# Half a of layer 1: sliding-window projections and attention placed ahead of the delta rule

**Profiler page.** One profiled execution on the slowest core, in us unless ns is written; L12 is line 12 of the kernel. 1 busy time (PEld: TensorE's weight loads), 2 busy tenths in 40 slices (PEclk: granted clock), 3 DMA queues, 4 the chain that ended last, 5 costly groups with the idle time before them and its releaser, 6 DMA issues.

```text
span 2643.9 us, 49449 instructions
## 1 busy us (share of the span) xinstructions
PE 2579.3 (98%) x21576; PEld 2260.9 (86%) x21576; DVE 1408.4 (53%) x2134; ACT 1018.9 (39%) x1524; POOL 301.5 (11%) x303
## 2 busy tenths in 40 slices
PE   8998899999999999999999999999999999999998
PEld 6678898777778777899999999987867889999998
DVE  5757676545465664465554354366456345433434
ACT  4334255433254452444233243344343234422323
POOL 0210003100000020141200020132101002000001
PEclk9999999999999999999999999999999999999999
DMA  5213122222332343222233334322254333333332
GB/s 171 73 50 115 41 65 66 73 65 73 103 105 78 107 139 88 84 69 73 74 91 92 91 95 138 88 73 80 73 176 136 96 96 118 91 89 96 89 96 81
DMA packets 428863, 244.31 MB, mean 92 GB/s; under 512 B 11814, under 2 KB 420893, under 8 KB 428128
## 3 DMA queue, kind: packets, MB, share of 16 engines
q1 hardware_dynamic: 428648, 241.15, 31.7%
HBM read 220.85 MB, written 21.10 MB: 92 GB/s over the span
## 4 chain that ended last, share of the span: by engine, by line
PE 80%; DVE 3%; ACT 2%; issue 1%; DMA 1%; POOL 0%; SPq 0%; DVEq 0%; ACTq 0%; POOLq 0%
PE ps L610 71%; PE ps L1292 1%; PE ps L1849 1%; PE ps L2605 1%; PE ps L2621 1%; PE ps L2620 1%; PE ps L2624 1%; PE ps L1833 1%; PE ps L1822 0%; DVE w_lo L532 0%; ACT w_hi L526 0%; DMA ds_states<-state_dn 0%; ACT window_a_scores L1923 0%; PE ps L2788 0%; PE ps L2600 0%
## 5 line engine op out<-in xcount | busy, mean ns | idle before, releaser
L526 ACT ACTIVATE w_hi<-w_raw 128x1024 fp32r<-128x1024 f32 x384 | 406.3, 1059 | 1152.2 <-PE ps L610 1148.8
L610 PE MATMUL ps<-act_hi,w_hi 128*128 128x260 f32 (+1 forms) x2688 | 746.1, 332 | 10.9 <-DVE w_lo L532 8.8
L610 PE MATMUL ps<-act_hi,w_lo 128*128 128x260 f32 (+1 forms) x2688 | 720.0, 322 | 0.0
L610 PE MATMUL ps<-act_lo,w_hi 128*128 128x260 f32 (+1 forms) x2688 | 718.2, 322 | 0.0
L532 DVE TENSOR_TENSOR w_lo<-w_raw,w_hi 128x1024 fp32r<-128x1024 f32 x384 | 477.9, 1244 | 164.1 <-ACT w_hi L526 163.8
L610 PEld LDWEIGHTS ps<-act_hi,w_hi 128*128 128x128 f32 x2688 | 448.2, 190 | 67.8 <-issue 15.2
L610 PEld LDWEIGHTS ps<-act_hi,w_lo 128*128 128x128 f32 x2688 | 448.0, 190 | 41.1
L610 PEld LDWEIGHTS ps<-act_lo,w_hi 128*128 128x128 f32 x2688 | 448.5, 190 | 35.9 <-issue 1.0
L842 DVE TENSOR_TENSOR x<-x,ps 128x512 f32<-128x512 f32 (+1 forms) x160 | 110.5, 691 | 296.2 <-PE ps L610 295.8
L610 PE MATMUL ps<-op_hi_b,w_hi 128*128 128x260 f32 x1280 | 260.8, 285 | 1.1 <-DVE w_lo L532 1.1
L610 PE MATMUL ps<-op_hi_a,w_hi 128*128 128x512 f32 x640 | 261.3, 408 | 0.3 <-DVE op_lo_a L819 0.3
(11 more groups left out here) (583 smaller groups left out, 2524.3 us busy)
## 6 DMA issues: line engine op xcount, KB each, us to landing
w_raw<-mlp_w_up SPq DMA_DIRECT2D x128, 512.0 KB, 4.1
w_raw<-mlp_w_down SPq DMA_DIRECT2D x128, 512.0 KB, 3.8
w_raw<-gla_w_in SPq DMA_DIRECT2D x48, 512.0 KB, 3.8
w_raw<-even_w_in SPq DMA_DIRECT2D x44, 512.0 KB, 3.8
w_raw<-even_w_out SPq DMA_DIRECT2D x16, 512.0 KB, 4.1
w_raw<-gla_w_out SPq DMA_DIRECT2D x16, 512.0 KB, 3.9
x_store_b<-x SPq DMA_DIRECT2D x2, 2080.0 KB, 10.2
x<-x_store_b SPq DMA_DIRECT2D x2, 2080.0 KB, 9.0
```

Of the source, the lines that this page charges most:

```text
L526: c.nc.scalar.activation(c.w_hi[:, slot], c.w_raw[:, slot], ACT.Copy).then_inc(c.hi_done, 1)
L610: last = t.matmul(c.ps[:, bank + i, 0:half.width], w[:, slot, k, :], x[:, k, half.cols(i)], start=(k == 0 and n == 0), stop=(k == KT - 1 a ...
```

**Timings so far.**

| | before |
|---|---|
| median of 3 timed runs | 2647.42 us (2647.22 to 2652.25) |
| span of the profiled execution, first to last instruction | 2643.9 us |
| PE busy (matmul) | 2579.3 us, 98% of the span |
| PEld busy (weight load) | 2260.9 us, 86% |
| DVE busy (VectorE) | 1408.4 us, 53% |
| ACT busy (ScalarE) | 1018.9 us, 39% |
| POOL busy (GpSimd) | 301.5 us, 11% |
| mean granted TensorE clock, as a share of full speed | 0.992 |
| share of the chain that ended last: PE | 80%, of it 71% on the dense products of L610 |

**Reference program.**

```python
def even_mixer(h, start, S0, conv_buf, k_past, v_past, w_in, conv_w, a_log, dt_bias, dn_norm, sinks, w_out):
    proj = h @ w_in                                    # 1024 -> 2824
    qkv, z, a, b, q_sw, k_sw, v_sw = _split(proj, [...])
    conv, new_buf = causal_conv(qkv, conv_buf, conv_w) # width 4, then silu
    qd, kd, vd = _split(silu(conv), [DN_QK, DN_QK, DN_V])
    qd, kd = l2norm(qd) * DN_DK ** -0.5, l2norm(kd)
    g = -exp(a_log) * softplus(a + dt_bias)
    o_dn, S = gated_delta_chunked(qd, kd, vd, g, sigmoid(b), S0)     # 4 heads, 128 x 128 state
    o_dn = rmsnorm(o_dn, dn_norm) * silu(z)
    o_sw, new_k, new_v = swa_attention(q_sw, k_sw, v_sw, ...)        # 8 query heads, 2 kv heads, window 128
    return concatenate([o_dn, o_sw], -1) @ w_out, S, new_buf, new_k, new_v
# per layer: x = x + mix;  x = x + square(relu(rmsnorm(x) @ w_up)) @ w_down
```

**Change tried.** Half a's six window tiles (four of queries, keys, values) are projected first, ahead of the twelve convolution tiles; half b keeps its order. The phase order of half a becomes window, gates, delta rule, finish. Window a's scratch now lies in slots T_K to T_V of half b's projections, which half b's convolution tiles write only when window a is over; gates a and delta a get slots T_SK and T_SV of half a as spare places. The squares of half b's first norm go to a buffer of their own (slots T_Z of half b) and no longer through the buffer that the convolution uses, so ScalarE's wait for the convolution goes. The paces of half a's gates, delta rule and window attention are longer. Waits follow the new order.

```diff
@@ -150,6 +150,7 @@
     c.norm_weight, c.norm_lowers, c.norm_half = [], [], []
+    c.window_tiles, c.gate_tiles, c.keys_end = {}, {}, {}
 
@@ -167,15 +168,24 @@
         if layer == 0:
+            def window_tiles():
+                for t in range(4):
+                    tile(half, 0, "proj", t, cols_view(even, E_Q + t * P), slot=T_SQ + t, norm=norm, scale=HD ** -0.5)
+                tile(half, 0, "proj", 0, cols_view(even, E_K), slot=T_SK, norm=norm)
+                tile(half, 0, "proj", 0, cols_view(even, E_V), slot=T_SV, norm=norm)
+                c.window_tiles[half.name] = n["g"]
+            if half is FIRST:
+                window_tiles()
             for slot, t0 in ((T_Q, 0), (T_K, 4), (T_V, 8)):
...
                          silu=(slot, slot + 4) if t == 3 else ())
+                if slot == T_K:
+                    c.keys_end[half.name] = n["g"]
             tile(half, 0, "proj", 0, cols_view(even, E_A, 2 * HEADS), slot=T_AB, norm=norm)
-            for t in range(4):
-                tile(half, 0, "proj", t, cols_view(even, E_Q + t * P), slot=T_SQ + t, norm=norm, scale=HD ** -0.5)
-            tile(half, 0, "proj", 0, cols_view(even, E_K), slot=T_SK, norm=norm)
-            tile(half, 0, "proj", 0, cols_view(even, E_V), slot=T_SV, norm=norm)
+            c.gate_tiles[half.name] = n["g"]
+            if half is SECOND:
+                window_tiles()
             for t in range(4):
@@ -395,7 +405,8 @@
     c.prompt_in = [c.sem(f"prompt_in{k}") for k in range(KT)]
-    c.first_squares = c.at("first_squares", [P, KT, FIRST.n], c.slot_at["a"](16))
+    c.first_squares = c.at("first_squares", [P, KT, FIRST.n], c.slot_at["a"](0))
+    c.early_sq = c.at("early_squares", [P, 2, SECOND.n], c.slot_at["b"](T_Z))
     (c.consts, c.turned, c.placed, c.gated) = map(c.sem, ("consts", "rows_turned", "rows_placed", "gates_made"))
@@ -655,6 +666,10 @@
 
+def squares_buffer(c, norm):
+    return c.early_sq if norm == c.early else c.h
+
+
 def scale_buffer(c, norm):
@@ -663,7 +678,7 @@
         act.wait_ge(c.added, KT * norm + k - 1)
-    c.nc.scalar.activation(c.h[:, k % 2, 0:n], x, ACT.Square).then_inc(c.squared, 1)
+    c.nc.scalar.activation(squares_buffer(c, norm)[:, k % 2, 0:n], x, ACT.Square).then_inc(c.squared, 1)
     if c.norm_lowers[norm] >= 0 and norm != c.early:
@@ -711,7 +726,6 @@
                 act.wait_ge(c.rows_b.S.sem, c.rows_b.S.end(0))
-                act.wait_ge(c.conved, c.conved_at[item.g])
                 nth = c.early_squares[item.g]
@@ -749,7 +763,7 @@
         pool.wait_ge(c.squared, KT * norm + k + 1)
-        sq = c.h[:, k % 2, 0:n]
+        sq = squares_buffer(c, norm)[:, k % 2, 0:n]
         if k == 0:
@@ -846,6 +860,8 @@
     elif tile.kind == "conv":
+        if tile.t == 0 and half is SECOND:
+            c.window["a"].over(dve)
         if tile.t:
@@ -1021,7 +1037,7 @@
         self.G = Turn(c.marks("gate_by_gpsimd", "mask0 mask1 " + " ".join(f"s{i}" for i in range(8))), turn)
-        self.paces = [2] * 7 if half is FIRST else [8, 6, 6, 4, 8, 4, 6, 4, 4]
+        self.paces = [2, 2, 4, 4, 2, 6, 2] if half is FIRST else [8, 6, 6, 4, 8, 4, 6, 4, 4]
 
@@ -1032,6 +1048,10 @@
 
+    def before(self, eng):
+        c = self.c
+        (c.window["a"] if self.half is FIRST else c.finish[0, "a"]).over(eng)
+
     def sync(self, sp):
@@ -1043,15 +1063,12 @@
         c, g, half = self.c, self.c.nc.gpsimd, self.half
-        if half is FIRST:
-            pool.wait_ge(c.rows_b.S.sem, c.rows_b.S.end(0))
-        else:
-            c.finish[0, "a"].over(pool)
+        self.before(pool)
         chunk_mask(c, pool, self.mask, half, 4, self.G)
...
             pool.wait_ge(*self.V.at("low"))
-        pool.wait_ge(c.silued, c.silued_at[c.first["proj", 0, half.name] + 7])
+        pool.wait_ge(c.silued, c.silued_at[c.keys_end[half.name] - 1])
         for group in range(2):
@@ -1063,15 +1080,12 @@
         c, t, half = self.c, self.c.nc.tensor, self.half
-        if half is SECOND:
-            c.finish[0, "a"].over(pe)
+        self.before(pe)
         yield
...
                 pe.wait_ge(*self.V.at("u3"))
-            elif half is FIRST:
-                pe.wait_ge(c.rows_b.S.sem, c.rows_b.S.end(0))
             pe.wait_ge(*self.G.at(f"s{HEADS * group + HEADS - 1}"))
@@ -1108,9 +1122,8 @@
         c, a, half = self.c, self.c.nc.scalar.activation, self.half
-        if half is SECOND:
-            c.finish[0, "a"].over(act)
-        else:
+        self.before(act)
+        if half is FIRST:
             act.wait_ge(c.gates_in, 48)
@@ -1138,14 +1151,12 @@
         y, t1, gs = self.y, self.t1, c.gates
-        if half is SECOND:
-            c.finish[0, "a"].over(dve)
-        else:
-            dve.wait_ge(c.rows_b.S.sem, c.rows_b.S.end(0))
+        self.before(dve)
+        if half is FIRST:
             dve.wait_ge(c.gated, 1)
...
             dve.wait_ge(c.gated, 2)
-        dve.wait_ge(c.evac_done, c.first["proj", 0, half.name] + 13)
+        dve.wait_ge(c.evac_done, c.gate_tiles[half.name])
         v.tensor_scalar(y[:], rows[0:8], gs[:, 0:1], gs[:, 1:2], ALU.mult, ALU.add).then_inc(*self.V("y"))
@@ -1237,7 +1248,7 @@
         if half is FIRST:
-            block = [3, 4, 2] + [2, 2] * (LEVELS - 1) + [1, 1, 2]
+            block = [5, 5, 3] + [2, 2] * (LEVELS - 1) + [2, 1, 1]
         else:
@@ -1756,7 +1767,7 @@
         if half is FIRST:
-            self.paces = [1, 2, 3, 1, 3, 1, 1, 2, 1] * n + [1, 3, 1, 1]
+            self.paces = [2, 3, 4, 2, 4, 2, 2, 2, 2] * n + [2, 3, 2, 2]
         else:
@@ -1782,7 +1793,11 @@
     def before(self, eng):
-        (self.c.delta["a"] if self.half is FIRST else self.c.delta_sample).over(eng)
+        c = self.c
+        if self.half is FIRST:
+            eng.wait_ge(c.rows_b.S.sem, c.rows_b.S.end(0))
+        else:
+            c.delta_sample.over(eng)
 
@@ -1811,7 +1826,7 @@
         self.before(pe)
-        pe.wait_ge(c.evac_done, c.first["proj", 0, half.name] + 19)
+        pe.wait_ge(c.evac_done, c.window_tiles[half.name])
 
@@ -1884,7 +1899,7 @@
         self.before(act)
-        act.wait_ge(c.evac_done, c.first["proj", 0, half.name] + 19)
+        act.wait_ge(c.evac_done, c.window_tiles[half.name])
 
@@ -1942,6 +1957,8 @@
             dve.wait_ge(c.delta_sample.tail_stored, 16 * 3)
+        else:
+            dve.wait_ge(c.gates_in, 48)
         for b, past in self.turns():
@@ -2230,7 +2247,7 @@
         elif self.half is FIRST:
-            c.window["a"].over(eng)
+            c.delta["a"].over(eng)
         else:
@@ -3101,7 +3118,7 @@
     a_at, b_at = c.slot_at["a"], c.slot_at["b"]
-    spare = [(a_at(23), a_at(25)), (b_at(23), b_at(25))]
+    spare = [(a_at(T_SK), a_at(T_SV + 1)), (a_at(23), a_at(25)), (b_at(23), b_at(25))]
     behind_a, behind_b = [(a_at(16), a_at(25))], [(b_at(16), b_at(25))]
@@ -3111,23 +3128,29 @@
 
-    def even(half, kept, more):
+    def even(half, more, through=()):
         n = half.name
-        at = first["proj", 0, n]
-        c.delta_gates[n] = DeltaGates(c, half, area(f"gates_{n}", kept, more), at + 13)
-        c.delta[n] = Delta(c, half, area(f"delta_{n}", kept, more))
-        phases.extend([c.delta_gates[n], c.delta[n]])
-        if half is SECOND:
-            c.delta_sample = DeltaSamples(c, area("ds", kept, more))
+
+        def gates_and_delta():
+            c.delta_gates[n] = DeltaGates(c, half, area(f"gates_{n}", 5120, more), c.gate_tiles[n])
+            c.delta[n] = Delta(c, half, area(f"delta_{n}", 5120, more))
+            phases.extend([c.delta_gates[n], c.delta[n]])
+
+        def window(places):
+            c.window[n] = Window(c, half, area(f"window_{n}", 5120, places), c.window_tiles[n])
+            phases.append(c.window[n])
+        if half is FIRST:
+            window(list(through))
+            gates_and_delta()
+        else:
+            gates_and_delta()
+            c.delta_sample = DeltaSamples(c, area("ds", 5120, more))
             phases.append(c.delta_sample)
-        through = [(a_at(T_K), a_at(T_V + HEADS))] if half is FIRST else []
-        c.window[n] = Window(c, half, area(f"window_{n}", 5120, more + through), at + 19)
-        phases.append(c.window[n])
-        if half is SECOND:
+            window(more)
             c.window_sample = WindowSamples(c, area("ws", 5120, more))
...
         c.finish[0, n] = Finish(c, half, 0, area(f"finish0_{n}", 5120, more))
-        c.finish[0, n].need = at + 23
+        c.finish[0, n].need = first["proj", 0, n] + 23
         phases.append(c.finish[0, n])
@@ -3144,8 +3167,8 @@
         phases.append(c.finish[1, n])
-    even(FIRST, 2048, spare)
-    even(SECOND, 5120, behind_a)
+    even(FIRST, spare, [(b_at(T_K), b_at(T_V + HEADS))])
+    even(SECOND, behind_a)
     odd(FIRST, behind_b)
...
     phases.append(SecondResidual(c))
```

**Outcome.** The edit hardly moved the run time (+0.26%).

| | before | after |
|---|---|---|
| median time, 15 runs each | 2647.78 us (2644.99 to 2652.25) | 2654.62 us (2650.90 to 2659.07) |
| ratio to before | | 1.0026 (95% interval 1.0019 to 1.0033) |
| profiled execution, time | | 2654.57 us |
| span | 2643.9 us | 2652.9 us |
| granted clock of the profiled execution | 0.992 | 0.991 |

The change costs 6.8 us. Part of it is TensorE's clock. By the last row, (1 - 0.9914) x 2647.8 = 22.8 us of full-speed time were lost before and (1 - 0.9896) x 2654.6 = 27.6 us after, 4.8 us more; but the two means come from different sets of runs, and two variants of the changed kernel that take the same time within 0.5 us had 0.9901 and 0.9908. In the pair of traces the span grew by 9.0 us, of which 4.2 us is longer busy time of the same matmuls (2579.3 to 2583.5 us) and 4.8 us is idle time.

The account below looks back on a forecast made before the run. TensorE was taken to bound the kernel. About 12 us of idle time and 3 us of clock gained, against 6 to 8 us more idle under the convolution, made about 8 us gained: 2639 us, range 2624 to 2655.

Parts of the forecast that it names:

- What bounds the kernel: Whole kernel: TensorE bounds it, and the change neither adds nor removes a matmul; some 40 us are at stake.
- The price of the move under the convolution: Window attention under half a's convolution tiles: VectorE about 93% busy over about 95 us, costing PE 6 to 8 us more idle.
- The gain in the delta rule and the gates: Half a's delta rule and gates: longer paces remove half their idle time, about 12 us, and 3 us of the clock.
- the sum: Stretch from about 40 to 412 us, the only place the change can act: about 8 us gained in all.
- The rival: Under half a's convolutions VectorE becomes the limit: over 20 us held back, clock down, about 2654 us; slower given 0.20.

**Why it came out slower when it was forecast faster.**

**The main cause.** Half a's window attention now runs under half a's convolution tiles, and VectorE can't carry both in its fixed order. From 80 to 120 us it was busy 38.26 of 40 us, PE waited for window scores, probabilities and keys, and its idle time in the window stage rose from 4.7 to 10.4 us, with the granted clock at 0.97 over 109 us where it had been 0.98 over 76. Three convolution taps of half a were then cut from 512 columns to 8, which leaves most of that convolution out. In the new order this took 20.1 us off VectorE in that stage and shortened half a's stretch, from its eighth projection tile to its first output tile, from 364.5 to 359.8 us; the ratio to the kernel before fell from 1.0026 to 0.9996 (0.9986 to 1.0006). In the old order the same cut brought 360.9 to 360.4 us and a ratio of 0.9994 (0.9986 to 1.0003). So the two orders stand 0.4 us apart without these taps (2647.56 and 2647.16 us, each ratio known to about 0.001), and 6.8 us apart with them. The account of the 6.8 us is then about 7.5 us lost in the window attention, 3.2 us gained in the stages behind it, and 2 to 3 us lost by a later start of half b's mixer.

**What bounds the kernel: right.** TensorE is 97 to 98% busy before and after, with the same 21576 matmuls, and all that moved was its idle time and its clock: in the pair of traces 4.8 us more idle, and 4.2 us more busy with the same matmuls.

**The price of the move under the convolution: right in size.** It was put at 6 to 8 us of idle time, from a VectorE busy 93% over about 95 us. Measured, 5.7 us more idle and, from 0.97 x 109 us and 0.98 x 76 us, about 1.8 us more lost to the clock: 7.5 us. The load was not the even one of the forecast. Its own terms (82% busy over twelve tiles of 5.5 us, and 31 us more) give about 90% of 95 us; measured were 90.0 of 109.0 us, 83%, with 96% over the densest 40 us, and there the waits began.

**The gain in the delta rule and the gates: the step that failed.** "I expect half of the delta rule's and gates' idle time to go, about 12 us, and 3 us of the clock with it." The idle time of that stage went from 24.9 to 18.6 us, the clock over it stayed at 0.96, and 3.0 us came back in the finish, which now ends against half a's first output tile: 3.2 us of gain, not 15. Two things were missed.

First, the paces themselves were worth less than the 15 us. The new order was run with the old paces of gates and delta rule, and with half b's mixer starting where it does in the kernel before: half a's stretch took 374.2 us, so the longer paces are worth 9.7 us of it (the kernel took 2660.45 us, ratio 1.0038, 1.0026 to 1.0051). With the old paces PE waited for the inverse's blocks 2.7, 2.4, 3.2 and 1.4 us, once in each of the four blocks; with the longer ones the first and the last of these waits are gone (the first block waits 1.0 us at a later step instead), but the two in the middle are 4.3 and 3.5 us, longer than they were. The looser spacing moved part of the wait and did not remove it.

Second, the forecast held the rest fixed while the order changed. With the old paces the new order is 13.3 us slower over half a's stretch: about 7 us in the window attention as above, and in gates and delta rule 28.1 us of idle time against 24.9 with the clock at 0.95 against 0.96. The gates' own waits did not grow by their new place (5.0 us in two waits against 5.1 in two before); those for what VectorE prepares of each chunk (`chunk_rest`) did, 7.4 us in all against 4.1. Why these grew was not tested.

**What the sum left out.** It said that the change can act only up to 412 us. Half a's steps take six slots more than before, so the whole mixer of half b starts three quarters of a tile later. From half a's first output tile to the third projection tile of layer 2 the traces of the four kernels with the old start take 545.6 to 547.0 us and those of the four with a later start 549.8 to 552.2 us: 4.6 us more in the mean. From there to the last tile the late ones are the faster, 1645.9 to 1649.0 us against 1648.0 to 1649.8, so 1.7 us of it comes back and some 3 us stay. The kernel before with this delay alone was timed at 1.0009 (1.0000 to 1.0018), so some 2 us and at most 4.8 us. It is the lesser cause. Taking the delay back in the changed kernel doesn't settle its share: the finish had to be packed tighter to make room and took 30.8 us where it had taken 27.3, and the kernel stayed at 1.0019 (1.0010 to 1.0028).

Why a later start costs is open. A delay of a whole tile, which meets every slot as before, cost as much in the trace (494.8 us over half a's MLP tiles against 488.0 before, ratio 1.0021), so it is not the place within the tile. What the traces show is PE's idle time over these tiles: 3.0 to 3.6 us with the old start, 5.0 to 5.4 us with six slots of delay, 7.4 us with eight. In all three kernels with six slots PE waits 1.6 us for the window scores of half b's single-token samples, at 924 to 930 us, and the clock falls within 2 us of its end; none of the four with the old start has this wait.

**The rival.** The way to the other side was named as it happened, VectorE as the limit under half a's convolutions and the clock pulled down, with 2654 us; but it was given as a loss of over 20 us and the measured term was 7.5 us. That the time came so close to 2654 us is luck: the gain on the other side was missing, and the later start of half b was added.

**What to carry to other kernels.**

- When a phase with its own vector work is moved under another stage, add the two loads over the densest few tiles, not over the whole stretch: here 83% on average was 96% over 40 us, and PE waited there.
- Looser spacing can move a chain's waits instead of removing them: here two of four went and the other two grew. Price an order and its paces apart, since over half a's stretch they were +13.3 and -9.7 us.
- In a program order woven by slots, every slot more in one phase delays all phases behind it; a forecast has to follow the delay to where it is absorbed.

**What the runs showed of the hardware.**

Two things. The convolution tap on 128x512 in two SBUF inputs takes 752 ns in the median, but three of half a's 36 in the changed kernel took 1106, 1654 and 1745 ns, each beginning while GpSimd was adding or copying the squares for half b's norm. By the trace, whose GpSimd spans are rough, that instruction had 0.57, 1.11 and 1.19 us left when the tap began, and the taps took 0.35, 0.90 and 0.99 us longer than the median: nearly all of that remainder. A tap that was already running when the addition began (start 155.25 us) took 754 ns. Source view of that line, kernel after (duration ns min/median/max):

```profile
L919 DVE SCALAR_TENSOR_TENSOR proj_a<-conv_in,vcols,proj_a x36: 743/752/1745, 72.0 to 167.0; 128x512 f32<-128x512 f32 x36
L919 DVE SCALAR_TENSOR_TENSOR proj_b<-conv_in,vcols,proj_b x36: 732/752/754, 221.5 to 338.5; 128x512 f32<-128x512 f32 x36
```

and the timelines of DVE and POOL around the second of them:

```profile
154.47 3.23 DVE L919 SCALAR_TENSOR_TENSOR proj_a<-conv_in,vcols,proj_a 128x512 f32<-128x512 f32 x3
155.63 1.52 POOL L773 TENSOR_TENSOR rb_early<-rb_early,early_squares 128x520 f32<-128x520 f32 x1 [16.74 <-ACT early_squares L681]
```

The three excesses sum to 2.2 us of VectorE's time in its fullest stage. In the kernel before, half a's 36 taps took 27.1 us in all and none was stretched, as they lay ahead of these sums; after, 29.3 us. The Trainium skill, "GPSIMD Engine Reference", section "Specifications", says that GpSimd shares its SBUF interfaces with VectorE and contends with vector instructions that have two SBUF inputs; this trace agrees, and puts up to 1.0 us on one instruction.

And the clock: in the changed kernel it fell from 2.4 to 1.2 GHz five times between 68 and 405 us, each time within 2 us of the end of a PE wait: of 2.6 us (ended at 135.3), 3.4 (147.4), 3.1 (204.0), 4.3 (274.5) and 3.5 us (328.0). One wait of 2.6 us, at 170.9, brought no fall. So a few waits cost a kernel that is 97% busy more than their own length: from tile 7 to tile 46 the clock was 0.97 over 364.5 us, about 11 us of full-speed time, on top of these waits. The Trainium skill, "TensorE: Matmul & The Clock Gate", Part 1, says that the throttled state is the default and that activity releases it; these falls behind waits agree with it. A wait is not the only thing that a fall can follow: in the changed kernel the clock fell at 722.3 us too, and PE's records show no idle time from 712 to 726 us; sixteen 8x8 products of half b's mixer ran from 719.5 to 721.2 us. What brought that fall was not tested.
